# 48 instead of 50 expert units in layer 0, row products behind the last down products, sums by TensorE and GpSimd

### What is the reference?

```python
def swiglu(x, wg, wu, wd):
    return (jax.nn.silu(x @ wg) * (x @ wu)) @ wd

    def step(acc, blk):
        toks, ws, e = blk
        yb = swiglu(x_pad[toks], wg[e], wu[e], wd[e]) * ws[:, None].astype(xf.dtype)
        return acc.at[toks].add(yb), None

    ...
def moe(h, w_r, b_r, wg, wu, wd, swg, swu, swd):
    eidx, w = route(h, w_r, b_r)
    return swiglu(h, swg, swu, swd) + routed_experts(h, eidx, w, wg, wu, wd)

    ...
            ctx = ctx + sc[5] * y_all[:B * Lc].reshape(B, Lc, D)
            x = x + sx[5] * y_all[B * Lc:].reshape(B, L, D)
        else:
            x = x + sx[5] * moe(hx.reshape(B * L, D), *moe_w).reshape(B, L, D)
    return rmsnorm(x, norm_final)
```

### What was edited?

- Layer 0 has 4 single units, 14 groups of (1, 1, 2) and one group of two pairs, 48 units, instead of 8 singles and 14 groups, 50 units.
- All one-hot products stand behind the last down products; before, the first of each stood ahead of the last gate and up products.
- Layer 0: the third pair of loaded rows goes to two free places of `xg`, and TensorE adds these two rows with the identity; VectorE adds the other six, all behind the last unit. The third load no longer waits for a down slot.
- Layer 0: the attention weights are asked for once the late rows have landed (`sp.wait_ge(late_in[0][1], 32)`).
- Layer 1, second tile: GpSimd does five of the additions, VectorE two.

```diff
--- before.py
+++ after.py
@@ -61,7 +61,7 @@
 
 def unit_list(l):
 
-    alone, mixed, paired = ((8, 14, 0), (4, 6, 9))[l]
+    alone, mixed, paired = ((4, 14, 1), (4, 6, 9))[l]
     sizes = [1] * alone + [1, 1, 2] * mixed + [2, 2] * paired
     assert sum(sizes) == NE
     return [(sum(sizes[:v]), n) for v, n in enumerate(sizes)]
@@ -506,7 +506,8 @@
         zero_rows = bc[:, 0, 0, :]
         spent_w = [WS[:, u, :].rearrange("p (a k d) -> p a k d", a=2, k=2) for u in (1, 2)]
         spent_d = [DN[:, u, :].rearrange("p (k d) -> p k d", k=2) for u in (1, 2)]
-        late_rows = [[[bc[:, 0, 0:2, :], bc[:, 1, 0:2, :], spent_d[0], spent_d[1]]],
+        turned = sorted((len(UNITS[0]) - k) % XG for k in (1, 3))
+        late_rows = [[[bc[:, 0, 0:2, :], bc[:, 1, 0:2, :], xg[:, turned[0]:turned[1] + 1:turned[1] - turned[0], :], spent_d[0]]],
                      [[bc[:, 0, 0:2, :], bc[:, 1, 0:2, :], spent_w[0][:, 0], spent_w[0][:, 1]],
                       [spent_w[1][:, 0], spent_w[1][:, 1], spent_d[0], spent_d[1]]]]
 
@@ -732,6 +733,7 @@
         late_in = [[sem(f"late_in_{i}_{half}") for half in range(2)] for i in range(2)]
         late_ready, late_full = sem("late_ready"), sem("late_full")
         zero_tile, zeroed = sem("zero_tile"), sem("zeroed")
+        late_sum = sem("late_sum")
         result = sem("result")
 
 
@@ -808,6 +810,8 @@
 
             def experts_over(l):
                 sp.wait_ge(E["gu_full", l], len(UNITS[l]))
+                if l == 0:
+                    sp.wait_ge(late_in[0][1], 32)
                 with overflow(sp, l):
                     sp.wait_ge(M["pe", l], NE * 5 * LT[l][1] + 1)
 
@@ -1216,13 +1220,18 @@
 
                 return (0, 1, 2 + len(UNITS[l]) % 2, 7)[2 * i + half]
 
-            def late_products(l, i, which):
+            def late_products(l, i):
+
                 n = len(UNITS[l])
+                loaded = late_rows[l][i][2] if l == 0 else None
                 for half in range(2):
-                    for j in which:
-                        mm = nc.tensor.matmul(ps[:, late_bank(l, i, half), :], late_hot[l][:, j, i * P:(i + 1) * P],
-                                              yb[:, (n - LATE + j) % YB, half * 512:(half + 1) * 512],
-                                              start=(j == 0), stop=(j == LATE - 1))
+                    cols = slice(half * 512, (half + 1) * 512)
+                    pairs = [(late_hot[l][:, j, i * P:(i + 1) * P], yb[:, (n - LATE + j) % YB, cols]) for j in range(LATE)]
+                    if l == 0:
+                        pairs += [(ident, loaded[:, k, cols]) for k in range(2)]
+                    for j, (left, right) in enumerate(pairs):
+                        mm = nc.tensor.matmul(ps[:, late_bank(l, i, half), :], left, right,
+                                              start=(j == 0), stop=(j == len(pairs) - 1))
                 return mm
 
             def experts(l):
@@ -1266,14 +1275,6 @@
                         else:
                             pe.wait_ge(E["gu_next", item % EXPERT_SLOTS], reloads(l, item) * 32)
                     at_least(pe, E["act_done", l], v - 1)
-                    if v == len(units) - 1:
-                        pe.wait_ge(late_ready, l + 1)
-                        pe.wait_ge(slot_table, UNITS_BEFORE[l] + len(units))
-                        pe.wait_ge(E["act_done", l], v)
-                        pe.wait_ge(E["y_read_a", l], v - 1)
-                        pe.wait_ge(E["y_read_d", l], v - 1)
-                        for t in range(LATE_TILES[l]):
-                            late_products(l, t, [0])
                     if n == 1:
                         gate_up(ps[:, 2 + i, :], lambda c: xgT[:, i, c * P:(c + 1) * P], (q + 1) % EXPERT_SLOTS, E["gu_full", l])
                     else:
@@ -1295,8 +1296,12 @@
                 down_of(len(units) - 1)
                 pe.wait_ge(E["y_read_a", l], len(units))
                 pe.wait_ge(E["y_read_d", l], len(units))
+                pe.wait_ge(late_ready, l + 1)
+                pe.wait_ge(slot_table, UNITS_BEFORE[l] + len(units))
+                if l == 0:
+                    pe.wait_ge(late_in[0][1], 32)
                 for t in range(LATE_TILES[l]):
-                    late_products(l, t, range(1, LATE)).then_inc(late_full, 1)
+                    late_products(l, t).then_inc(late_full, 1)
 
             def overflow_pe(l):
                 t0, tiles = LT[l]
@@ -1327,8 +1332,9 @@
                 with overflow(pe, l):
                     pe.wait_ge(M["act", l], NE * nb * 4)
                     pe.wait_ge(M["dve", l], NE * nb * 4)
+                    pe.wait_ge(M["xg", l], NE * nb * 16 + LATE_TILES[l] * 64)
                     for t in range(LATE_TILES[l]):
-                        mm = late_products(l, t, range(LATE))
+                        mm = late_products(l, t)
                     mm.then_inc(M["pe", l], 1)
 
             def layer_moe(l):
@@ -2073,9 +2079,10 @@
                             dve.wait_ge(M["out", l], n * 16 + 16)
                     dve.wait_ge(M["pe", l], NE * nb * 5 + 1)
                     dve.wait_ge(M["xg", l], NE * nb * 16 + LATE_TILES[l] * 64)
-                    again = Chain(dve, step)
-                    again.n = NE * nb * 4 + 1
-                    add_rows(l, 0, (0, 1), again)
+                    if l:
+                        again = Chain(dve, step)
+                        again.n = NE * nb * 4 + 1
+                        add_rows(l, 0, (0, 1), again)
 
             def experts_phase(l):
                 t0, tiles = LT[l]
@@ -2250,16 +2257,23 @@
                     step(v)
                     if v == len(units) - 2:
                         late_hots()
-                dve.wait_ge(late_in[0][0], (32, 64)[l])
-                add_rows(l, 0, (0, 1), link)
+                if l:
+                    dve.wait_ge(late_in[0][0], 64)
+                    add_rows(l, 0, (0, 1), link)
                 rows_out_half(len(units) - 1)
                 overflow_dve(l)
                 for i in range(LATE_TILES[l]):
-                    if i:
-                        dve.wait_ge(late_in[i][0], 32)
-                        add_rows(l, i, (0, 1), link)
-                    dve.wait_ge(late_in[i][1], (32, 64)[l] if i == 0 else 32)
-                    add_rows(l, i, (2, 3), link)
+                    if l == 0:
+                        dve.wait_ge(late_in[0][0], 32)
+                        add_rows(0, 0, (0, 1), link)
+                        dve.wait_ge(late_in[0][1], 32)
+                        add_rows(0, 0, (3,), link)
+                    elif i == 0:
+                        dve.wait_ge(late_in[0][1], 64)
+                        add_rows(1, 0, (2, 3), link)
+                    else:
+                        dve.wait_ge(late_sum, 5)
+                        add_rows(1, 1, (3,), link)
                     total = late_rows[l][i][0][:, 0, :]
                     dve.wait_ge(late_full, l + i + 1)
                     for half in range(2):
@@ -2519,9 +2533,9 @@
                         late_load(0, 0)
                         late_load(0, 1)
                 if l == 0:
+                    pool.wait_ge(E["xT_full", l], len(units))
+                    late_load(0, 2)
                     pool.wait_ge(E["y_full", l], SPENT[l][0])
-                    late_load(0, 2)
-                    pool.wait_ge(E["y_full", l], SPENT[l][1])
                     late_load(0, 3)
                     store(len(units) - 1)
                 else:
@@ -2539,6 +2553,16 @@
                     pool.wait_ge(E["stored", l, i], stores_of(l, i, STORES[l]) * 16)
                 with overflow(pool, l):
                     overflow_pool(l)
+                if l:
+                    pool.wait_ge(late_in[1][0], 32)
+                    pool.wait_ge(late_in[1][1], 32)
+                    a, b, c = late_rows[1][1][0:3]
+                    for n, (to, v) in enumerate(((a, a[:, 1, :]), (b, b[:, 1, :]), (c, c[:, 1, :]), (a, b[:, 0, :]), (a, c[:, 0, :]))):
+                        if n == 3:
+                            pool.wait_ge(late_sum, 3)
+                        if n == 4:
+                            pool.wait_ge(late_sum, 4)
+                        nc.gpsimd.tensor_tensor(to[:, 0, :], to[:, 0, :], v, ALU.add).then_inc(late_sum, 1)
                 for k in range(4 * (tiles - LATE_TILES[l])):
                     if k >= 3:
                         pool.wait_ge(combine_used, k - 2)
```

### What did one profiled run look like?

How to read it: one execution, slowest core, us unless ns; L and a number is a source line. 1 busy time by engine, 2 the same in 40 slices (tenths; PEclk the granted TensorE clock), 3 DMA queues, 4 the chain that set the end, 5 groups by cost and what they waited for, 6 DMA issues and landing times.

```text
span 2302.4 us, 20223 instructions
## 1 busy us (share of the span) xinstructions
PE 2053.8 (89%) x7285; PEld 961.8 (42%) x7285; DVE 669.2 (29%) x1759; ACT 425.7 (18%) x885; POOL 584.4 (25%) x605
## 2 busy tenths in 40 slices
PE   5999999989889999999999778977779999878784
PEld 2664544444444444444444234433434444323231
DVE  4224220243372222222121254145451111111105
ACT  2210011330101112111112111044212212111111
POOL 2000000000003445545455100000014555455531
PEclk9999999999989999999999889988889999999997
DMA  9325312250327999999999854252258999999995
GB/s 323 140 73 207 112 54 73 74 207 21 158 95 260 339 378 419 404 409 397 387 387 387 311 226 159 115 202 90 104 210 311 390 396 402 375 418 414 402 399 219
DMA packets 137367, 601.44 MB, mean 261 GB/s; under 512 B 23561, under 2 KB 24372, under 8 KB 84080
## 3 DMA queue, kind: packets, MB, share of 16 engines
q0 software_dynamic: 86912, 478.15, 52.4%
q1 hardware_dynamic: 46992, 118.57, 13.9%
q10 hardware_dynamic: 3360, 3.37, 0.5%
HBM read 580.41 MB, written 62.39 MB: 279 GB/s over the span
## 4 chain that ended last, share of the span: by engine, by line
PE 72%; DMA 16%; DVE 8%; ACT 2%; issue 2%; POOL 0%; DVEq 0%; SPq 0%; POOLq 0%; ACTq 0%
PE ps L838 51%; DMA arena<-in_exp_w_up,arena 13%; PE ps L1121 9%; PE ps L1138 4%; PE ps L1236 3%; PE ps L865 3%; PE ps L845 2%; DMA arena<-y_rows 1%; DMA arena<-in_w_ada 1%; DMA arena<-in_da_w_in 1%; DVE arena L2032 1%; DVE arena L2352 1%; ACT arena L1443 0%; ACT arena L1384 0%; PE ps L1204 0%
## 5 line engine op out<-in xcount | busy, mean ns | idle before, releaser
L838 PE MATMUL ps<-arena 128*128 128x512 f32 (+5 forms) x3282 | 1354.5, 574 | 57.4 <-DMA arena<-in_hy_freq 13.2
L838 PEld LDWEIGHTS ps<-arena 128*128 128x128 f32 (+2 forms) x3282 | 627.7, 206 | 670.4 <-issue 599.2
L1121 PE MATMUL ps<-arena 128*64 128x512 f32 x1216 | 291.6, 635 | 57.1 <-DMA arena<-in_exp_w_up,arena 57.1
L2225 DVE SCALAR_TENSOR_TENSOR arena<-ps,arena 128x256 f32<-128x256 f32 x90 | 60.4, 671 | 636.8 <-ACT arena L1611 636.8
L2398 POOL DMA_INDIRECT arena<-in_exp_w_gate,arena x122 | 123.5, 1013 | 400.9 <-PE ps L1121 199.8
L2446 POOL DMA_DIRECT2D h_rows<-arena x6 | 3.2, 539 | 806.1 <-DVE arena L1766 806.1
L1121 PEld LDWEIGHTS ps<-arena 128*64 128x64 f32 x1216 | 98.8, 145 | 225.6 <-issue 225.6
L1443 ACT ACTIVATE arena<-ps 128x512 f32<-128x512 f32 (+3 forms) x185 | 98.7, 546 | 447.2 <-PE ps L838 266.1
L845 PE MATMUL ps<-arena 128*128 128x128 f32 x535 | 96.2, 296 | 70.6 <-DVE arena L2341 19.8
L1611 ACT ACTIVATE arena<-ps 128x256 f32<-128x256 f32 x90 | 34.8, 387 | 668.8 <-PE ps L1121 337.6
L2218 DVE COPY arena<-ps 128x512 f32<-128x512 f32 x90 | 62.2, 691 | 305.4 <-PE ps L838 179.3
(11 more groups left out here) (230 smaller groups left out, 936.0 us busy)
## 6 DMA issues: line engine op xcount, KB each, us to landing
arena<-in_w_ada SPq DMA_DIRECT2D x24, 2048.0 KB, 8.9
arena<-y_rows POOLq DMA_DIRECT2D x24, 1024.0 KB, 8.2
arena<-in_ab_w_in SPq DMA_DIRECT2D x9, 2048.0 KB, 9.9
y_rows<-arena POOLq DMA_DIRECT2D x3, 4096.0 KB, 19.5
arena<-in_da_w_in SPq DMA_DIRECT2D x6, 2048.0 KB, 20.8
arena<-in_ab_w_out SPq DMA_DIRECT2D x3, 2048.0 KB, 8.0
arena<-in_exp_w_gate SPq DMA_DIRECT2D x6, 1024.0 KB, 20.0
arena<-in_exp_w_up SPq DMA_DIRECT2D x6, 1024.0 KB, 21.9
```

The lines of the kernel that those rows point to most:

```text
L838: mm = nc.tensor.matmul(dst, l, r, start=(i == 0), stop=(i == last))
L1121: mm = nc.tensor.matmul(dst[j * HALF_SLOTS:(j + 1) * HALF_SLOTS, :], x[:, c * P + j * HALF_SLOTS:c * P + (j + 1) * HALF_SLOTS], w[j][:, :, ...
L2225: V.scalar_tensor_tensor(out=act_chunks(act[:, i, :]), in0=pairs_of(ps[:, 2 + i, ED:2 * ED]), scalar=slot_w[:, v:v + 1], in1=pairs_of(gsil ...
```

### What were the times without the change?

| what | value |
|---|---|
| time, median of 3 runs | 2302.11 us (2298.4 to 2302.49) |
| the profiled execution | 2304.27 us |
| its span in the profile | 2302.4 us |
| TensorE busy | 2053.8 us (89%) |
| VectorE busy | 669.2 us (29%) |
| GpSimd busy | 584.4 us (25%) |
| DMA | 601.44 MB, mean 261 GB/s |
| chain that ended last | PE 72%, DMA 16%, DVE 8% |

### Faster or slower?

New time over old: 0.9958, so close to no change.

| what | before | changed |
|---|---|---|
| time, median of 7 runs each | 2301.25 us (2296.45 to 2303.01) | 2288.94 us (2287.52 to 2299.06) |
| ratio | | 0.9958, 95% interval 0.9946 to 0.9969 |
| span of the profiled execution | 2302.4 us | 2286.6 us |
| TensorE busy | 2053.8 us | 2033.0 us |
| VectorE busy | 669.2 us | 656.2 us |

The change makes the kernel faster by 0.42%, some 10 us, a third of the 29 us that were forecast. (The medians lie 12.3 us apart; the ratio is taken over all runs, whose times spread by up to 11.5 us within one kernel, and its interval is 7 to 12 us.) The two spans differ by 15.8 us, but 5.5 us of that lie ahead of the first expert unit of layer 0, in code that the change does not touch; the remaining 10.3 us agree with the ratio. So from here on the spans are compared stretch by stretch.

What follows compares the result with a forecast made beforehand. Layer 0's singles were taken as bound by TensorE, pairs by DMA, mixed groups at the edge; terms of 11 + 3 + 4 + 5 + 6 = 29 us gave 2273 us, 8 times in 10 between 2262 and 2290 us.

Steps and rivals of the forecast that it cites:

- the end of layer 1: Layer 1's end: 5 us less from early products leaving the path, 6 us less from GpSimd taking additions; 11 us together.
- Four singles for two pairs: Layer 0's expert units: four singles (47 us) become two pairs (36 us), 11 us less.
- The products that left the front of layer 0's last gate and up products: Layer 0's last unit: products of 1.96 us and about 1 us of waiting leave that place, 3 us less.
- The first tile's sum behind layer 0: Behind layer 0's experts: late load saves 8 us, ten products cost about 9 against 5 of additions; net 4 us less.
- The attention weights come just in time: After layer 0's experts: weights asked for some 13 us later are still expected just in time for their first product.
- the early products that leave the path: Layer 1's end: 5.37 us with 1.33 of waiting leave, two products join before the first tile's sum; 5 us less.
- VectorE's additions taken over by GpSimd: Layer 1's second tile: six of eight 1.24 us additions gone, 7.4 us, up to 2 us of waiting; 6 us less.

### Why was the prediction right on layer 0's units and wrong at the end of layer 1?

The main cause of the measured gain is the unit list: four single units fewer, two pairs more. With that line alone the kernel took 2292.8 us beside 2301.47 us (ratio 0.9962, interval 0.9948 to 0.9977), against 0.9958 (0.9946 to 0.9969) for the whole change. The rest of the change saves in layer 0 and loses in layer 1, and nets about 1 us by the ratios, too little to tell from nothing. The gain is a third of the forecast mainly because the end of layer 1 became 3.6 us longer where 11 us less were forecast.

- Four singles for two pairs, forecast 11 us. The direction and the reason held: a unit costs TensorE 11.8 us whether it has one expert or two, while the pairs wait for DMA (in the changed kernel a pair's weights took 23.5 us from request to landing). The stretch of the experts became 8.0 us shorter with the unit list alone. The term was 3 us too large. It priced a pair by its DMA time alone, 18 us. In the kernel with the unit list alone TensorE waited 16.3 us for expert weights (7.0 before), and behind the longest wait, 8.7 us, the gate and up products took 9.10 us at a granted clock of 0.78, where they took 7.09 at 1.00 in the kernel before. The forecast had no term for that; how the 3 us divide is open.
- The products that left the front of layer 0's last gate and up products, forecast 3 us: 5.8 us (the experts' stretch fell from 570.0 to 564.2 us; in five more kernels without these products it lies between 564.2 and 565.1). Both terms together, 14 us forecast, came to 13.8: two misses of 3 us that cancel, which is luck.
- The first tile's sum behind layer 0, forecast 4 us less: 2.3 us more (34.7 us from the last gate and up products to the sum, 32.4 before). Two sizes were off. The late load takes 9.44 us, where the forecast took the 5.11 us of another load of that size. That one was the wrong measure: 1.38 MB were moved in its time, against 2.76 MB in the 9.44 us, in which a second late load and the rows' stores ran beside it. And the ten products behind it take 11.24 us, not 9. Asking for the attention weights later is worth 5.5 us of this (40.2 us with the weights asked for at once); TensorE's ten products lose more than that.
- The attention weights come just in time: right, though they were asked for 16.3 us later behind the last gate and up products, not 13; TensorE waits 6.1 us for them in both kernels. From the sum to the products behind the last of them it is 118.2 us, 121.0 before. How close this is was seen when the two rows were given back to VectorE: the sum came 6.5 us earlier, and TensorE then waited 14.3 us for the weights in all, so that nothing was won. They had been asked for at the same time (1294.64 and 1295.04 us), but the next tile's rows, asked for 6.7 us earlier, took DMA time from them.
- The end of layer 1 is the step that failed. Forecast: 11 us less, 5 for the early products that leave the path and 6 for VectorE's additions taken over by GpSimd. Measured: 57.3 us instead of 53.7 from the start of TensorE's last step to the end, 3.6 us more, 14.6 us of error.
  - The forecast counted six of eight additions as gone, 7.4 us, and set only up to 2 us of waiting against them. VectorE made seven and now makes two, so five are gone, 6.2 us. GpSimd starts when the last late load has landed, and that load is asked for last and takes 20.5 us. Its five additions took 11.5 us, in which VectorE stood idle for 8.5 us. The price per addition, 2.3 us, was inside the estimate of 1.2 to 2.5 us; the start was not looked at. VectorE, free from 2264.3 us, would have needed only 8.8 us for all seven. With the sums given back to VectorE this stretch took 55.3 us: the transfer costs 2 us instead of saving 6. The Trainium skill, "GPSIMD Engine Reference", section "4.1 Engine selection", puts GpSimd at about half of VectorE's speed for an addition of two tiles; this case's trace agrees, 2.33 us against 1.24 us.
  - The early products did leave the path of the last gate and up products, which start 5 us earlier by that. The end does not see it: with the products put back the stretch is the same 57.3 us. The late loads begin only when the earlier rows' stores have landed, VectorE waits for them (4.46 us) ahead of its copy of the last down product, and TensorE's twelve products, 13.1 us in one piece, wait for the copy. With the products and the sums both put back the stretch took 55.1 us, in the kernel before 53.7; the early products took 1.35 us more in the former, at a lower granted clock (0.54 against 0.68). So the forecast 5 us were not saved, and whether the move costs up to 1.6 us (55.3 against 53.7) is not shown.

The error in sum: 14.6 us at the end of layer 1 and 6.3 at the first tile's sum, less 2.8 us that the stretch behind that sum became shorter, make 18 of the 19 us between 29 and 10.

What stays open: how the 3 us of the unit list's term divide; why the stretch behind the first tile's sum is 2.8 us shorter (1.5 us of it appear with the unit list alone), and how the end of layer 1 would stand if the late loads, or GpSimd's first three additions, could start earlier; neither was tried.

### What carries over to other kernels?

An addition given to a second engine saves only what that engine can do before the first one is free: look for when its data land, not only for what one addition costs. When work is taken off the front of a stage, follow the loads that its end needs; if they start on another event, the stage starts earlier and ends at the same time. Work that ends sooner frees its buffers sooner, and the loads that this lets in can hold up another transfer that came just in time.

### What did the hardware show that was not expected?

The same late load of 1 MB in layer 0 took 9.44 us with the attention weights held back and 14.24 us with them in flight, while a load of that size took 5.1 us in the kernel before between 1350 and 1400 us, where the DMA share was 0.28. The 2 MB loads of the attention weights took at most 26.6 us in the changed kernel and up to 35.12 us when the next tile's rows were asked for 6.7 us earlier. Executions of one and the same code differ by up to 5.8 us ahead of the first expert unit (706.3 to 712.1 us), which is half of what this change brings; the difference of two spans alone would have overstated it.
